# Attention scores of two heads on the two row halves of TensorE's array

### What is the reference?

```python
def attn_heads(aq, ak, av, q_g, k_g):
    q = rms_norm(aq.reshape(B, T, A_HEADS, A_HEAD_DIM), q_g)
    k = rms_norm(ak.reshape(B, T, A_HEADS, A_HEAD_DIM), k_g)
    v = av.reshape(B, T, A_HEADS, A_HEAD_DIM)

def attend(q, k, v, dist, valid, rel_bias):
    bias = rel_bias[:, jnp.clip(dist, -REL_CLIP, REL_CLIP) + REL_CLIP]
    s = jnp.einsum("bqhd,bkhd->bhqk", q, k) * (A_HEAD_DIM ** -0.5) + bias
    if valid is not None:
        s = jnp.where(valid, s, -jnp.inf)
    p = jax.nn.softmax(s, axis=-1)
    return jnp.einsum("bhqk,bkhd->bqhd", p.astype(v.dtype), v)
```

### What was edited?

Queries are stored two heads to a tile, as the keys are, with no zeros. A step makes eight score blocks: four of the even head in one bank from partitions 0 to 63, four of the odd head in a second bank from partitions 64 to 127, the two halves in turn; 140 steps instead of 280. `PT` and the bias table are laid out with the even heads first and the odd heads behind, so an exponential is still 128x512. The query multiply on VectorE is one of full height instead of two of half; the mask multiply and the wipe of `am` become two each. The marks of the steps follow, and one hand-set shift goes. The small tile of the running streams keeps padded queries.

```diff
+AS = 4
+def bursts_of(nk, hg):
+    n0 = -(-2 * nk // AS)
+    return range(0, n0) if hg == 0 else range(n0, -(-4 * nk // AS))
+def banks_in(nk, q):
+    return 2 * (min(AS * q + AS, 4 * nk) - AS * q) // 4
...
-            for q in range(nk):
+            for q in bursts_of(nk, hg):
                 if before is not None:
-                    u = max(u, done[(j - 1, hg if before == nk else 1)] + 0.1)
-                out.append((u, ("as", t, j, nk * hg + q)))
-                u += 1
+                    u = max(u, done[(j - 1, 1 if before != nk or AS * q + AS > 2 * nk else 0)] + 0.1)
+                out.append((u, ("as", t, j, q)))
+                u += banks_in(nk, q)
...
-    ("as", "m", 2, 8): 0.65,
...
-        aqT = sb("aqT", [128, 8 * 512], BF16)
+        aqT = sb("aqT", [128, 4 * 512], BF16)
...
-                    for i4 in range(4):
-                        h, jj = (4 * nb + i4) // nk, (4 * nb + i4) % nk
-                        _, slot, kt = keyt[jj]
-                        i = pe.matmul(bank(s)[:, i4 * 128:(i4 + 1) * 128], lhsT=KTv[:, slot, h // 2, kt * 128:(kt + 1) * 128],
-                                      rhs=aqv[sm][:, h, c0:c0 + 128], start=True, stop=True)
+                    for pair in range(banks_in(nk, nb) // 2):
+                        for n in (2 * pair, 2 * pair + 1):
+                            for e in turn(*room(s, n), n):
+                                W.wait_ge(*e)
+                        b0 = AS * nb + 4 * pair
+                        for i4 in range(4):
+                            c4, jj = (b0 + i4) // nk, (b0 + i4) % nk
+                            _, slot, kt = keyt[jj]
+                            for hh in range(2):
+                                r = slice(64 * hh, 64 * hh + 64)
+                                i = pe.matmul(bank(s, 2 * pair + hh)[:, i4 * 128:(i4 + 1) * 128], lhsT=KTv[r, slot, c4, kt * 128:(kt + 1) * 128],
+                                              rhs=aqTv[r, c4, c0:c0 + 128], start=True, stop=True)
...
-                        for hh in range(2):
-                            r = slice(hh * 64, hh * 64 + 64)
-                            i = dve.scalar_tensor_tensor(out=aqv[sm][r, 2 * c4 + hh, 0:NT], in0=QR[qr][r, 0:NT], scalar=gqk[r, 0:1],
-                                                         in1=rstd[r, 0:NT], op0=ALU.mult, op1=ALU.mult)
-                        i.then_inc(*tick("d_q", (t, c4), ends=done))
+                        dve.scalar_tensor_tensor(out=aqTv[:, c4, 0:NT], in0=QR[qr][:, 0:NT], scalar=gqk[:, 0:1],
+                                                 in1=rstd[:, 0:NT], op0=ALU.mult, op1=ALU.mult).then_inc(*tick("d_q", (t, c4), ends=done))
...
-                    dve.tensor_tensor(out=PTv(nk)[:, hs, lo:hi, :], in0=PTv(nk)[:, hs, lo:hi, :], in1=EBMv[:, hs, e0:e0 + hi - lo, :],
-                                      op=ALU.mult).then_inc(*tick("d_PT", key))
+                    for hh in range(2):
+                        i = dve.tensor_tensor(out=PTv(nk)[:, hh, hs, lo:hi, :], in0=PTv(nk)[:, hh, hs, lo:hi, :], in1=EBMv[:, hh, hs, e0:e0 + hi - lo, :],
+                                              op=ALU.mult)
+                    i.then_inc(*tick("d_PT", key))
```

More of the change, by code:

```diff
@@ L152, in m_marks, with blocks_of @@
     return out
+AS = 4
[4 more added lines that the diff above has]
+    return 2 * (min(AS * q + AS, 4 * nk) - AS * q) // 4
+def blocks_of(nk, q, n):
+    return n % 2, AS * q + 4 * (n // 2)
 def a_marks(T):
@@ L197, in bank_uses @@
         return [("fv",) + s[1:]]
-    if kind in ("xb", "gt", "fm", "gc", "as", "ac", "at", "mh", "go") or kind == "ft" and s[2][0] == "a":
+    if kind == "as":
+        return banks_in(len(keys_of(TILES[s[1]], s[2])), s[3]) * [s]
+    if kind in ("xb", "gt", "fm", "gc", "ac", "at", "mh", "go") or kind == "ft" and s[2][0] == "a":
         return [s]
@@ L605, in build_pass @@
         PTs = mixT[:, 3016:3656].rearrange("p (h t q) -> p h t q", h=8, t=5)
-        EBMv = EBM[:].rearrange("p (h j q) -> p h j q", h=8, j=2)
+        EBMv = EBM[:].rearrange("p (s h j q) -> p s h j q", s=2, h=4, j=2)
         vm = v3(vmk[:], 2)
@@ L618, in build_pass @@
         thgv = {False: v3(thg[:], 8), True: v3(thgs[:], 8), "last": v3(hT2[0][:], 8)}
-        aqv = {False: v3(aqT[:], 8), True: v3(aqs, 8)}
+        aqTv, aqsv = v3(aqT[:], 4), v3(aqs, 8)
         mixv = {False: v3(mixT[:], 8), True: v3(mixs[:], 8)}
@@ L692, in PTv, with ready @@
         def PTv(nk):
-            return PT[:, 0:8 * nk * 128].rearrange("p (h j q) -> p h j q", h=8, j=nk)
+            return PT[:, 0:8 * nk * 128].rearrange("p (s h j q) -> p s h j q", s=2, h=4, j=nk)
+        def ready(t, j, nk, hg):
+            end = 2 * nk * (hg + 1) - 1
+            return (t, j, end // AS), 2 * (end % AS // 4) + 1
         def masked(nk):
@@ L850, in tensor_program @@
                     W.wait_ge(*at("d_q", (t, 3))); W.wait_ge(*at("d_k", (t, 3)))
-                    for e in turn(*room(s)):
-                        W.wait_ge(*e)
-                    for i4 in range(4):
-                        h, jj = (4 * nb + i4) // nk, (4 * nb + i4) % nk
-                        _, slot, kt = keyt[jj]
-                        i = pe.matmul(bank(s)[:, i4 * 128:(i4 + 1) * 128], lhsT=KTv[:, slot, h // 2, kt * 128:(kt + 1) * 128],
-                                      rhs=aqv[sm][:, h, c0:c0 + 128], start=True, stop=True)
-                    last = j == T.nsub - 1 and nb == 2 * nk - 1
-                    i.then_inc(*tick("p_s", key, ends=[(f"aq{c4}", t) for c4 in range(4)] if last else []))
+                    last = j == T.nsub - 1 and nb == -(-4 * nk // AS) - 1
+                    for pair in range(banks_in(nk, nb) // 2):
[10 more added lines that the diff above has]
+                                              rhs=aqTv[r, c4, c0:c0 + 128], start=True, stop=True)
+                        done = [(f"aq{c4}", t) for c4 in range(4)] if last and pair == banks_in(nk, nb) // 2 - 1 else []
+                        i.then_inc(*tick("p_s", (key, pair), ends=done))
                 elif kind == "ap":
@@ L871, in tensor_program @@
                         for jj, (_, slot, kt) in enumerate(keyt):
-                            i = pe.matmul(bank(s)[:, o0:o0 + 65], lhsT=PTv(nk)[:, h, jj, :], rhs=Vv[:, slot, kt, h, :],
+                            i = pe.matmul(bank(s)[:, o0:o0 + 65], lhsT=PTv(nk)[:, h % 2, h // 2, jj, :], rhs=Vv[:, slot, kt, h, :],
                                           start=(jj == 0), stop=(jj == nk - 1))
@@ L894, in tensor_program @@
                                     i = pe.matmul(bank(s, hg)[:, o0:o0 + 16], lhsT=KTv[:, 1, h // 2, tk * 128:(tk + 1) * 128],
-                                                  rhs=aqv[sm][:, h, c0:c0 + 16], start=True, stop=True)
+                                                  rhs=aqsv[:, h, c0:c0 + 16], start=True, stop=True)
                                 else:
                                     i = pe.matmul(bank(s, hg)[0:16, o0:o0 + 16], lhsT=KTn[:, h // 2, c0:c0 + 16],
-                                                  rhs=aqv[sm][:, h, c0:c0 + 16], start=True, stop=True)
+                                                  rhs=aqsv[:, h, c0:c0 + 16], start=True, stop=True)
                         i.then_inc(*tick("p_s", (t, j, hg)))
@@ L973, in scalar_program @@
                             i = act.activation(out=relt[:, h * 256:(h + 1) * 256], in_=relt[:, h * 256:(h + 1) * 256],
-                                               func=AF.Exp, bias=relc[:, h:h + 1], scale=1.0)
+                                               func=AF.Exp, bias=relc[:, 2 * h4 + k:2 * h4 + k + 1], scale=1.0)
                         i.then_inc(*tick("a_eb", k))
@@ L1135, in scalar_program @@
                     nk = len(keys_of(T, j))
-                    W.wait_ge(*at("p_s", key))
                     prev = before(UK, UN, (t, j))
[L1138 to L1142, removed]
+                    for n in range(banks_in(nk, nb)):
+                        W.wait_ge(*at("p_s", (key, n // 2)))
+                        b0 = AS * nb + 4 * (n // 2)
+                        if prev is not None:
+                            same = nk == len(keys_of(TILES[prev[0]], prev[1]))
+                            W.wait_ge(*at("p_o", prev + (1 if not same or b0 + 4 > 2 * nk else 0,)))
+                        o = ((n % 2) * 4 * nk + b0) * 128
+                        act.activation(out=PT[:, o:o + 512], in_=bank(s, n)[:, :], func=AF.Exp, scale=0.125) \
+                            .then_inc(*tick("a_P", (key, n), ends=[room(s, n)]))
                 elif kind == "ass":
@@ L1158, in vector_program @@
             W = Waits(dve)
-            dve.memset(aqT[:], 0.0)
             dve.memset(aqs, 0.0).then_inc(*tick("d_set", "zeros"))
@@ L1181, in vector_program @@
                         W.wait_ge(*at("a_eb", k)); W.wait_ge(*C.total("c_small"))
-                        dve.tensor_tensor(out=EBMv[:, 4 * k:4 * k + 4, :, :],
```

(29 more changed lines are left out.)

### What does the profiler show before the change?

The page is one execution under the profiler, slowest core; times in us unless marked ns, Lnnn a source line. Parts: engine busy times, 40 slices in busy tenths (PEclk is TensorE's granted clock), DMA queues, the critical chain, the costliest instruction groups (busy, mean ns, idle before and its releaser), DMA issues.

```text
span 1275.7 us, 29199 instructions; the slowest of 8 cores (1264.5 to 1275.7 us)
## 1 busy us (share of the span) xinstructions
PE 1196.8 (94%) x8531; PEld 641.2 (50%) x8690; DVE 885.6 (69%) x1647; ACT 762.5 (60%) x1560; POOL 330.6 (26%) x508
## 2 busy tenths in 40 slices
PE   4848889998999999999999999999999999999998
PEld 2413456455554555445554455455554555445553
DVE  4486776845788468884699578974789468984445
ACT  3645667555665666755776556654765666657540
POOL 5114241244311232122221232122221241222313
PEclk9978989999999999999999999999999999999999
DMA  8999673497884556566464656646464546557473
GB/s 172 212 231 189 163 124 109 120 199 219 209 239 122 171 155 190 150 221 201 135 204 135 202 164 197 182 134 191 142 213 128 181 152 186 152 200 214 131 235 115
DMA packets 125671, 222.90 MB, mean 175 GB/s; under 512 B 22272, under 2 KB 24080, under 8 KB 125264
## 3 DMA queue, kind: packets, MB, share of 16 engines
q1 hardware_dynamic: 104304, 197.17, 50.4%
q0 software_dynamic: 20464, 22.59, 12.0%
q10 hardware_dynamic: 752, 1.27, 0.3%
HBM read 201.24 MB, written 40.17 MB: 189 GB/s over the span
## 4 chain that ended last, share of the span: by engine, by line
PE 76%; issue 7%; DVE 6%; ACT 4%; DMA 3%; POOL 1%; DVEq 0%; ACTq 0%; POOLq 0%; SPq 0%; another core or an unknown queue 0%
PE ps_B L761 39%; PE ps_B L931 9%; PE ps_B L943 8%; PE ps_B L771 6%; PE ps_B L856 5%; PE ps_B L872 2%; DVE sb_CA L1289 1%; DVE sb_aqT L1360 1%; DMA sb_ring<-w_all 1%; PE ps_B L752 1%; DMA sb_xin<-x_p 1%; DMA wscr<-sb_ring 1%; PE ps_B L745 1%; DMA sb_scr<-x_p 1%; PE ps_B L820 1%
## 5 line engine op out<-in xcount | busy, mean ns | idle before, releaser
L761 PE MATMUL ps_B<-sb_hT,sb_ring 128*128 128x512 bf16 x2719 | 656.2, 383 | 19.2 <-DVE sb_hT L1204 4.3
L761 PEld LDWEIGHTS ps_B<-sb_hT,sb_ring 128*128 128x128 bf16 x2816 | 263.4, 98 | 291.5 <-issue 26.3
L1141 ACT ACTIVATE sb_PT<-ps_B 128x512 bf16<-128x512 f32 x280 | 167.1, 603 | 68.7 <-PE ps_B L856 68.1
L1289 DVE SCALAR_TENSOR_TENSOR sb_CA<-sb_zr,sb_cpack,sb_CA 128x512 f32<-128x512 bf16 x192 | 151.4, 789 | 22.0 <-POOL sb_zr L1557 6.6
L771 PE MATMUL ps_B<-sb_ring,sb_hT 128*128 128x512 bf16 x500 | 124.3, 389 | 13.8 <-DVE sb_mixT L1308 7.3
L1643 POOL TENSOR_TENSOR sb_mixT<-sb_scr 128x512 bf16<-128x512 f32 x60 | 82.1, 1368 | 208.1 <-DVE sb_scr L1502 174.6
L1084 ACT ACTIVATE sb_thg<-ps_B,sb_bfm_h 128x512 bf16<-128x512 f32 x120 | 83.4, 696 | 64.6 <-PE ps_B L761 62.5
L943 PE MATMUL ps_B<-sb_ring,sb_mixT 128*128 128x512 bf16 x486 | 115.3, 379 | 2.4 <-POOL sb_mixT L1643 0.9
L1502 DVE SCALAR_TENSOR_TENSOR sb_scr<-sb_thg,ps_B 128x512 f32<-128x512 bf16 x116 | 77.9, 684 | 52.9 <-PE ps_B L931 46.9
L856 PEld LDWEIGHTS ps_B<-sb_aqT,sb_KTr 128*128 128x128 bf16 x1120 | 82.8, 98 | 59.5 <-issue 5.6
L856 PE MATMUL ps_B<-sb_aqT,sb_KTr 128*128 128x128 bf16 x1120 | 106.7, 220 | 3.0 <-ACT sb_thg L1084 2.9
(11 more groups left out here) (259 smaller groups left out, 1837.0 us busy)
## 6 DMA issues: line engine op xcount, KB each, us to landing
sb_ring<-wscr SPq DMA_DIRECT2D x476, 256.0 KB, 3.5
sb_ring<-w_all POOLq DMA_DIRECT2D x68, 256.0 KB, 8.8
wscr<-sb_ring SPq DMA_DIRECT2D x68, 256.0 KB, 8.3
sb_xin<-x_p SPq DMA_DIRECT2D x30, 512.0 KB, 4.9
sb_ybuf<-x_p SPq DMA_DIRECT2D x56, 256.0 KB, 3.9
y_p<-sb_ybuf SPq DMA_DIRECT2D x56, 256.0 KB, 2.7
v_p<-sb_stage SPq DMA_DIRECT2D x8, 256.0 KB, 2.4
k_p<-sb_KTr POOLq DMA_DIRECT2D x2, 1024.0 KB, 6.0
```

What stands on the lines that cost most here:

```text
L761: i = pe.matmul(bank(s)[:, 0:NT], lhsT=wv[:, kc, :], rhs=hTv[p][:, kc, 0:NT], start=(kc == 0), stop=(kc == 7))
L1141: act.activation(out=PT[:, nb * 512:(nb + 1) * 512], in_=bank(s)[:, :], func=AF.Exp, scale=0.125) \
L1289: dve.scalar_tensor_tensor(out=acc, in0=zr[z][:, jt:jt + 512], scalar=cw[:, ch * 4 + jt:ch * 4 + jt + 1], in1=acc, op0=ALU.mult, op1=ALU.a ...
```

### How long did it take before?

| | before |
|---|---|
| time, median of 3 runs | 1279.33 us (1278.94 to 1279.55) |
| span of the profiled execution, slowest core | 1275.7 us |
| spans of the 8 cores | 1264.5 to 1275.7 us |
| TensorE matmul busy | 1196.8 us (94%) |
| TensorE weight loads busy | 641.2 us (50%) |
| VectorE busy | 885.6 us (69%) |
| ScalarE busy | 762.5 us (60%) |
| GpSimd busy | 330.6 us (26%) |
| busy from 600 to 750 us: TensorE, VectorE, ScalarE | 148.78, 112.44, 91.44 us |
| granted TensorE clock from 600 to 750 us | 1.00 |
| chain that ended last, share of TensorE | 76% |

### What happened to the run time?

Change in run time: -0.33%.

| | before | after |
|---|---|---|
| time, median of 5 runs | 1279.33 us (1277.35 to 1280.60) | 1275.05 us (1273.25 to 1276.84) |
| ratio, 95% interval | | 0.9967 (0.9955 to 0.9979) |
| profiled execution: its slowest core | 1275.7 us | 1273.6 us |
| spans of the 8 cores | 1264.5 to 1275.7 us | 1261.5 to 1273.6 us |

A forecast was written before the change was run, and what follows sets the result against it. TensorE was taken to bound the kernel, busy 148.8 of 150 us between 600 and 750 us. Saving 27 us by overlap and adding 25 us of row-count switches gave 2 to 3 us less: 1277 us, range 1254 to 1305.

The forecast's parts named there:

- new waits: Coarser score steps ask for two free banks at once, which may cost a few us; not in the sum.
- overlap of the halves: TensorE score steps: eight blocks take 0.26 us where two steps took 0.45; 0.19 us on 140 steps, 27 us less.
- two changes of row count: TensorE around each score step: 0.09 us a switch, two a step, 0.18 us on 140 steps, 25 us more.
- the cancelling: On TensorE, 27 us saved on score steps against 25 us added by row-count switches: 2 to 3 us less.
- 16-row matmuls: Where the kernel passes from 128 rows to 16 and back, matmuls start 0.12 us apart, against 0.03 within one shape.
- other way out: Score steps: no overlap, or slow successive weight loads; nothing saved, switches remain, about 1305 us; no own chance, slower overall 0.41.
- halving the number of query multiplies: VectorE does 32 query multiplies where it did 64; claimed not on the path, VectorE having slack.
- the split: VectorE's mask multiply is split in two; claimed not on the path; no size given.

### Why the prediction held, and where its reasons failed

The forecast was 1277 us, in 1254 to 1305, faster slightly likelier than slower; 1275.05 us was measured, 4.3 us less than before. The main cause of that gain is VectorE's lighter query multiply, which alone is worth 8 us; new waits around the coarser score steps took about half of it back. Three things set the time, and the forecast had one of them right.

- The score steps on TensorE. The forecast: overlap of the halves saves 0.19 us a step, two changes of row count cost 0.18, 2 to 3 us less in all. The records agree closely: two heads' blocks start 3 ns apart, the changes cost 0.096 and 0.092 us, and eight blocks take 0.426 us instead of 0.446. Put at full height with all else of the change kept (each block then holds the sum of two heads' scores), the kernel had the ratio 0.9971 to the kernel before, against 0.9967 with the halves; in the traces the halves are worth 1 us over five tiles. So the cancelling was read rightly from 16-row matmuls elsewhere in the kernel, and it is no cause of a 4 us gain. The forecast's other way out, 1305 us with halves that do not overlap or with weight loads that hold them up, did not come about.
- VectorE's relief. The forecast said that halving the number of query multiplies is not on the path. This is the step that failed, and it is the main cause of the measured gain. With nothing but that relief in the kernel before (the odd heads' scores are then left at zero), the time fell by 8 us (ratio 0.9938, 0.9925 to 0.9950); with the old multiplies and an equally long fill at the start put back into the changed kernel, it rose to 1.0048 (1.0036 to 1.0061), 10 us above the changed kernel. The relief's 8 us lie in the stretches in which TensorE makes the query, key and value projections of attention and the value projection of the mLSTM branch: 234.8 us over seven tiles before, 226.6 with the relief alone, 226.7 after the whole change. TensorE's waits there went from 5.7 us to 0.9. In that stretch of the fifth tile VectorE was busy 29.38 of 32.73 us; the forecast went by its 112 of 150 us from 600 to 750, which mixes that stretch with slack ones.
- New waits. The forecast allowed the coarser steps a few us of new waits but did not put them in the sum. They cost about as much as half of the relief: the whole change is 4 us faster, the relief alone 8. With TensorE's price of a block as before, the coarser steps made the score stretches of five tiles 3.8 us longer (560.1 us with the changed kernel at full height, 556.3 with the relief alone), and TensorE's waits in them went from 1.8 to 5.1 us. The largest sum among them is TensorE waiting for VectorE's masked product of the mLSTM branch, 2.3 us in four waits on one core of the changed kernel. Splitting the mask multiply is not their cause: with one multiply again the ratio stayed at 0.9965, so the forecast was right that the split is not on the path. What is left is the coarseness of the steps, two banks asked for at once among it, and the order in which they leave the work; that is by elimination, as no run changed the order alone.

The sum of the three is 8 us won, some 5 lost, 1 won. The forecast came near by a term that was right and small and by two that it left out and that half cancelled; that the number fell so near is luck.

### What carries over to other kernels?

When an engine is busy nearly all the time, ask of the others in each stretch, not over a span: an engine at 69% of the span was at 90% where TensorE needed its results, and 32 multiplies there in place of 64 were worth more than all the work on the matmuls. Where a record is longer than the work it holds, waits hide between starts, so compare the starts of the same work in two traces. A change with several parts is best tried with its cheapest part alone: here that part, 32 multiplies of full height instead of 64 of half, measured twice the gain of the whole. It was measured with the odd heads' scores left at zero; a whole kernel that has it without the coarser steps was not built.

### What did the hardware show that was not expected?

- A VectorE multiply of 64 partitions takes as long as one of 128: median 752 ns each, of 512 columns. (The means, 885 and 1008 ns, differ because about as many long ones, up to 2.6 us, stand among 64 and among 32; why those are long was not tried.)
- Blocks of 64 rows start in twos even where neighbours in the program lie on the same half: 0, 13, 67, 80 ns, against 0, 3, 66, 70 with the halves in turn. Whether the engine kept the program's order there, the records do not show.
- A change between 64 and 128 rows costs TensorE 0.09 to 0.10 us each way, after 512 columns and after 128 alike; four of them in a step instead of two, with half of the overlap gone, made the kernel 32 us slower than the kernel before.
